# Loading the recurrent layer's first weights and rows into attention memory during the last output projections, and putting its first norm first

## The diff under test

`attend`'s keys, values and queries now live in tiles on the right side of SBUF that outlive it. During its tail, ScalarE's queue loads the three head weights into the keys' tile and the first projection's weights (x_c) into the values' tile; SyncE's queue, behind the last value pages, loads x, the norm's row, the gate weights and the small vectors. `mlstm` uses them where they lie, with semaphores that `attend` raises, and itself loads only the z and o weights and `skip`. On its engines the first norm stands before GpSimd's two multiplications, TensorE turns x after the weights are turned, and the product G is made behind the first tile's x_c projection, in other banks. The decode part of `mlstm` names the same tiles by their new places.

```diff
...
@@ -744,9 +744,8 @@
         UN = GR * HP
         RING = 5
         OWN = 2
-        KT = s.sb("KT", [P, HP, SEQ])
-        QT = [s.sb(f"QT{i}", [P, 512]) for i in range(3)]
-        V = s.sb("V", [P, NT, AW])
+        KT, V = keep["KT_heads"], keep["V_first"]
+        QT = [keep["QT_x"][:, 0:512], keep["QT_x"][:, 512:D], keep["QT_small"][:, :]]
         yA = [s.sb(f"yA{i}", [P, HP, 512]) for i in range(2)]
         yB = s.sb("yB", [P, KC - HP, 512])
         PT = [s.sb(f"PT{i}", [P, 2, 512]) for i in range(3)]
...
@@ -954,6 +955,17 @@
                 for j in range(2):
                     page = sp.value_load(pages[k // 32:k // 32 + 1, 2 * (k % 32) + j:2 * (k % 32) + j + 1], min_val=0, max_val=N_PHYS - 1)
                     sp.dma_start(vpage[slot_of[k]][:, j, :], io["cache_v"][bass.ds(page * P, P), :]).then_inc(vp_in[slot_of[k]], 16)
+            sp.wait_ge(used, USED_ALL)
+            sp.dma_start(keep["QT_x"][:], io["h1"][0:P, :]).then_inc(soon["x"], 16)
+            sp.dma_start(KT[:, 3, 0:D], io["norm_g"][1, :].partition_broadcast(P)).then_inc(soon["g_row"], 16)
+            with nc.allow_non_contiguous_dma(reason="gates are eight wide, convolution weights by channel"):
+                sp.dma_start(QT[2][:, 400:464].rearrange("p (k c) -> p k c", k=KC), io["odd_w_in"][:, 3 * CW:3 * CW + 8].rearrange("(k p) c -> p k c", p=P)).then_inc(soon["gates"], 16)
+                sp.dma_start(QT[2][:, 464:468], io["odd_b_i"].partition_broadcast(P)).then_inc(soon["small"], 16)
+                sp.dma_start(QT[2][:, 468:472], io["odd_b_f"].partition_broadcast(P)).then_inc(soon["small"], 16)
+                sp.dma_start(QT[2][:, 472:480], io["conv_b"].rearrange("(c p) -> p c", p=P)).then_inc(soon["small"], 16)
+                for j in range(4):
+                    sp.dma_start(QT[2][:, 480:512].rearrange("p (k j) -> p k j", k=KC)[:, :, j], io["conv_w"][j, :].rearrange("(c p) -> p c", p=P)).then_inc(soon["small"], 16)
+            sp.dma_start(KT[:, 3, D:2 * D], io["norm_c"].partition_broadcast(P)).then_inc(soon["small"], 16)
 
         @block.gpsimd
         def _(pool):
@@ -1074,6 +1086,10 @@
                 for k, j in scale_at[i]:
                     scale_page(k, j)
             invert(UN - 1)
+            for n, name in enumerate(("w_q", "w_k", "w_v")):
+                act.dma_start(KT[:, n, :].rearrange("p (h c e) -> p h c e", h=CH, c=2), io[name].rearrange("h (c p) e -> p h c e", p=P)).then_inc(soon["heads"], 16)
+            for k in range(KC):
+                act.dma_start(V[:, 2 * k:2 * k + 2, :].rearrange("p t c -> p (t c)"), io["odd_w_in"][k * P:(k + 1) * P, 0:CW]).then_inc(soon["first"], 16)
             for i in range(STEPS, STEPS + TAIL):
                 for e in range(t_end[i], t_end[i + 1]):
                     evacuate(e)
@@ -1416,21 +1432,23 @@
 
     with ExitStack() as st:
         s = Scope(nc, st, "ml")
-        w = s.sb("w", [P, KC, ODD_COLS])
-        wq, wk, wv = (s.sb(n, [P, CH, 2, CD]) for n in ("wq", "wk", "wv"))
-        g_row, ngh, skiph = (s.sb(n, [P, D]) for n in ("g_row", "ngh", "skiph"))
-        cw = s.sb("cw", [P, KC, 4])
-        cb = s.sb("cb", [P, KC])
-        b_if = s.sb("b_if", [P, 2 * CH])
+        heads, w_xc, x, few = keep["KT_heads"], keep["V_first"][:].rearrange("p (k a) c -> p k (a c)", k=KC), keep["QT_x"], keep["QT_small"]
+        wq, wk, wv = (heads[:, i, :].rearrange("p (h c e) -> p h c e", h=CH, c=2) for i in range(3))
+        g_row, ngh = heads[:, 3, 0:D], heads[:, 3, D:2 * D]
+        w_if = few[:, 400:464].rearrange("p (k c) -> p k c", k=KC)
+        b_if, cb = few[:, 464:472], few[:, 472:480]
+        cw = few[:, 480:512].rearrange("p (k j) -> p k j", k=KC)
+        skiph = s.sb("skiph", [P, D], side="right")
+        w_zo = s.sb("w_zo", [P, KC, 2 * CW], side="right")
+        soon = keep["early"]
         bank_stack = st.enter_context(ExitStack())
         bank_scope = Scope(nc, bank_stack, "mb")
         B = [bank_scope.ps(f"B{i}") for i in range(8)]
-        GATES = 3 * CW
         A1 = CD + 1
 
         with ExitStack() as st2:
             s2 = Scope(nc, st2, "mp")
-            x = s2.sb("x", [P, D])
+            s2.taken += list(soon.values())
             xT = s2.sb("xT", [P, KC, P])
             xcT = s2.sb("xcT", [P, KC, P + 3])
             cv = s2.sb("cv", [P, KC, P])
...
@@ -1488,17 +1507,11 @@
 
             @block.sync
             def _(sp):
-                sp.sem_inc(ld["x"], 16 * LEAD)
+                sp.sem_inc(ld["x"], 16 * (LEAD + 1))
                 sp.sem_inc(y_stored, 16 * LEAD)
-                sp.dma_start(x[:], io["h1"][0:P, :]).then_inc(ld["x"], 16)
-                for n, dst in (("w_q", wq), ("w_k", wk)):
-                    sp.dma_start(dst[:], io[n].rearrange("h (c p) e -> p h c e", p=P)).then_inc(w_qk, 16)
-                with nc.allow_non_contiguous_dma(reason="gates are eight wide"):
-                    sp.dma_start(w[:, :, GATES:GATES + 8], io["odd_w_in"][:, GATES:GATES + 8].rearrange("(k p) c -> p k c", p=P)).then_inc(w_gate, 16)
-                for sem, lo, hi in ((w_first, 0, CW), (w_z, CW, 2 * CW), (w_o, 2 * CW, 3 * CW)):
+                for sem, lo in ((w_z, 0), (w_o, CW)):
                     for k in range(KC):
-                        sp.dma_start(w[:, k, lo:hi], io["odd_w_in"][k * P:(k + 1) * P, lo:hi]).then_inc(sem, 16)
-                sp.dma_start(wv[:], io["w_v"].rearrange("h (c p) e -> p h c e", p=P)).then_inc(w_v, 16)
+                        sp.dma_start(w_zo[:, k, lo:lo + CW], io["odd_w_in"][k * P:(k + 1) * P, CW + lo:2 * CW + lo]).then_inc(sem, 16)
 
                 def body(t, first=False, last=False):
                     if not last:
@@ -1534,16 +1547,17 @@
                 pool.wait_ge(const, 7)
                 nc.gpsimd.affine_select(out=sel[:], in_=sel[:], compare_op=ALU.not_equal, fill=1.0, base=0,
                                         pattern=[[-1, CH], [0, P]], channel_multiplier=1).then_inc(const, 1)
-                pool.wait_ge(loads, 16 * 10)
-
-                nc.gpsimd.tensor_tensor(ngh[:], ngh[:], keep["half"][:].to_broadcast([P, D]), ALU.mult).then_inc(const, 1)
-                nc.gpsimd.tensor_tensor(skiph[:], skiph[:], keep["half"][:].to_broadcast([P, D]), ALU.mult).then_inc(const, 1)
 
                 def norm(t):
                     wait_stage(pool, q["xn"], t, back=1)
                     wait_stage(pool, q["msq"], t)
                     nc.gpsimd.tensor_tensor(rstd[:], msq[:], keep["minus_half"][:], ALU.pow).then_inc(q["rstd"], 1)
                 norm(0)
+                pool.wait_ge(loads, 16)
+                pool.wait_ge(soon["small"], 16 * 8)
+
+                nc.gpsimd.tensor_tensor(ngh[:], ngh[:], keep["half"][:].to_broadcast([P, D]), ALU.mult).then_inc(const, 1)
+                nc.gpsimd.tensor_tensor(skiph[:], skiph[:], keep["half"][:].to_broadcast([P, D]), ALU.mult).then_inc(const, 1)
 
                 def body(t, first=False, last=False):
                     if not last:
@@ -1555,15 +1569,7 @@
 
             @block.scalar
             def _(act):
-                act.dma_start(g_row[:], io["norm_g"][1, :].partition_broadcast(P)).then_inc(loads, 16)
-                act.dma_start(ngh[:], io["norm_c"].partition_broadcast(P)).then_inc(loads, 16)
                 act.dma_start(skiph[:], io["skip"].partition_broadcast(P)).then_inc(loads, 16)
-                act.dma_start(b_if[:, 0:CH], io["odd_b_i"].partition_broadcast(P)).then_inc(loads, 16)
-                act.dma_start(b_if[:, CH:2 * CH], io["odd_b_f"].partition_broadcast(P)).then_inc(loads, 16)
-                with nc.allow_non_contiguous_dma(reason="convolution weights by channel"):
-                    act.dma_start(cb[:], io["conv_b"].rearrange("(c p) -> p c", p=P)).then_inc(loads, 16)
-                    for j in range(4):
-                        act.dma_start(cw[:, :, j], io["conv_w"][j, :].rearrange("(c p) -> p c", p=P)).then_inc(loads, 16)
                 begin(act, "ssq a_xT a_xc a_th a_cv0 a_z a_abs a_e a_ln a_o a_u a_kw a_v a_w a_dd a_inter")
 
                 def square(t):
@@ -1577,20 +1583,15 @@
                     for m in range(2):
                         op = nc.scalar.activation(xT[:, 4 * m:4 * m + 4, :], B[4 + m][:].rearrange("p (k n) -> p k n", k=4), ACT.Copy)
                     op.then_inc(q["a_xT"], 1)
+                act.wait_ge(soon["x"], 16)
                 square(0)
-
-                wait_stage(act, q["ssq"], 0)
-                act.wait_ge(wT_turned, 2)
                 for j, dst in enumerate((wqT, wkT)):
+                    act.wait_ge(wT_turned, j + 1)
                     for h in range(CH):
                         op = nc.scalar.activation(dst[h // 2][:, h % 2, :, :], B[4 * j + h][:].rearrange("p (e d) -> p e d", e=2), ACT.Copy)
-                op.then_inc(wT_copied, 1)
-                act.wait_ge(g_made, 1)
-                for h in range(CH):
```

(92 more changed lines are left out.)

## The computation

```python
xn = rmsnorm(h, g)
xc, z, o, ig, fg = _split(xn @ w_in, (C_WIDTH, C_WIDTH, C_WIDTH, C_HEADS, C_HEADS))   # 1024, 1024, 1024, 4, 4
xconv, new_buf = causal_conv(xc, buf, cw, cb)
xconv = jax.nn.silu(xconv)
xh = xconv.reshape(B, L, C_HEADS, C_HEAD_DIM)                                         # 4 heads of 256
q = jnp.einsum('blhd,hde->blhe', xh, wq)
k = jnp.einsum('blhd,hde->blhe', xh, wk)
v = jnp.einsum('blhd,hde->blhe', xc.reshape(B, L, C_HEADS, C_HEAD_DIM), wv)
log_i = ig.astype(F32) + b_i
log_f = jax.nn.log_sigmoid(fg.astype(F32) + b_f)
hc, C, n, m = mlstm_chunkwise(q, k, v, log_i, log_f, C0, n0, m0)
...
y = (jax.nn.sigmoid(o) * hn + skip * xconv) * jax.nn.silu(z)
return (h + y @ w_out).astype(h.dtype), (C, n, m, new_buf)
```

## The kernel as it stood

| | |
|---|---|
| median of 3 | 3478.22 us (3475.65 to 3479.62) |
| span of the profiled execution | 3476.2 us |
| TensorE (PE) busy | 3203.9 us, 92% of the span |
| VectorE (DVE) busy | 2077.2 us, 60% |
| ScalarE (ACT) busy | 1054.1 us, 30% |
| HBM traffic | 130 GB/s over the span |

### One profiled run, no edit

How to read it: one execution, slowest core, us unless ns; L and a number is a source line. 1 busy time by engine, 2 the same in 40 slices (tenths; PEclk the granted TensorE clock), 3 DMA queues, 4 the chain that set the end, 5 groups by cost and what they waited for, 6 DMA issues and landing times. The chain is left out here.

```text
span 3476.2 us, 44460 instructions
## 1 busy us (share of the span) xinstructions
PE 3203.9 (92%) x14057; PEld 1762.4 (51%) x14057; DVE 2077.2 (60%) x3076; ACT 1054.1 (30%) x2538; POOL 152.6 (4%) x280
## 2 busy tenths in 40 slices
PE   2999999999869999999998679999999999995998
PEld 0444444444434433333333257766776677663443
DVE  1688797788757878878886414443444344433334
ACT  1111111111027455556466123232323232322222
POOL 0000000000021100000000100000000000000000
PEclk8999999999969999999999889999999999997999
DMA  5566666666555655646655440000000000005463
GB/s 207 172 188 206 190 198 203 191 204 198 169 173 184 223 160 185 207 139 187 187 170 158 146 159 13 24 12 12 12 23 14 12 12 20 16 7 141 152 208 123
DMA packets 233121, 452.27 MB, mean 130 GB/s; under 512 B 37689, under 2 KB 61241, under 8 KB 231914
## 3 DMA queue, kind: packets, MB, share of 16 engines
q1 hardware_dynamic: 191210, 377.97, 34.6%
q0 software_dynamic: 11424, 38.28, 3.2%
q10 hardware_dynamic: 30320, 34.15, 3.0%
HBM read 394.32 MB, written 55.98 MB: 130 GB/s over the span
## 5 line engine op out<-in xcount | busy, mean ns | idle before, releaser
L524 PE MATMUL ep_PJ<-ep_w,ep_xT 128*128 128x512 f32 x1792 | 782.2, 596 | 10.4 <-ACT ep_xT L384 10.4
L524 PEld LDWEIGHTS ep_PJ<-ep_w,ep_xT 128*128 128x128 f32 x1792 | 338.5, 191 | 419.6 <-issue 413.2
L1819 PE MATMUL mb_B<-ml_w,mp_xT 128*128 128x512 f32 x1024 | 446.4, 594 | 0.0
L445 DVE TENSOR_TENSOR ep_kpage<-ep_kpage,ep_q_bc 128x1024 f32<-128x1024 f32 x256 | 311.3, 1216 | 130.5 <-DMA ep_kpage<-in_cache_k_dram 130.5
L453 DVE TENSOR_REDUCE g_scores<-ep_kpage 128x1024 f32 (+1 forms) x256 | 311.5, 1217 | 11.5 <-DVE ep_kpage L445 3.3
L1819 PEld LDWEIGHTS mb_B<-ml_w,mp_xT 128*128 128x128 f32 x1024 | 192.5, 190 | 229.6 <-issue 229.1
L1160 DVE TENSOR_TENSOR at_acc<-at_acc,at_vpage 128x1024 f32<-128x1024 f32 x240 | 293.8, 1224 | 16.4 <-ACT at_vpage L1063 6.8
L1048 ACT ACTIVATE at_PT<-at_S,g_negc 128x512 f32<-128x512 f32 (+3 forms) x320 | 181.1, 617 | 291.4 <-PE at_S L1263 291.2
L1063 ACT ACTIVATE at_vpage<-at_vpage,g_scores 128x64 f32<-128x64 f32 x1008 | 252.1, 339 | 49.0 <-DMA at_vpage<-in_cache_v_dram 48.9
L1107 DVE TENSOR_REDUCE at_mpart<-at_S 128x2 f32<-128x1024 f32 (+3 forms) x160 | 170.3, 1065 | 137.3 <-PE at_S L1235 88.2
L1832 PE MATMUL mb_B<-mp_xT,ml_w 128*128 128x128 f32 x2048 | 252.0, 290 | 0.0
(11 more groups left out here) (483 smaller groups left out, 3498.5 us busy)
## 6 DMA issues: line engine op xcount, KB each, us to landing
ep_kpage<-in_cache_k_dram SPq DMA_DIRECT2D x512, 256.0 KB, 2.9
at_vpage<-in_cache_v_dram SPq DMA_DIRECT2D x512, 256.0 KB, 2.9
ep_w<-in_even_w_in_dram SPq DMA_DIRECT2D x8, 1796.0 KB, 26.9
ml_w<-in_odd_w_in_dram SPq DMA_DIRECT2D x24, 512.0 KB, 16.3
ep_x<-in_x_prompt_dram SPq DMA_DIRECT2D x16, 512.0 KB
scratch_mix<-ep_mixed SPq DMA_DIRECT2D x16, 512.0 KB, 3.0
at_xh<-in_x_prompt_dram POOLq DMA_DIRECT2D x32, 256.0 KB, 3.4
at_stage<-scratch_mix POOLq DMA_DIRECT2D x32, 256.0 KB, 4.1
```

The source lines that it names most:

```text
L445: nc.vector.tensor_tensor(kpage[i][:], kpage[i][:], q_bc[r][:].unsqueeze(1).to_broadcast([P, 2, AW]), ALU.mult).then_inc(pr[i], 1)
L524: op = nc.tensor.matmul(BANK[name][:], xT[r][:, k, :], w[:, k, COL[name]:COL[name] + 512], start=k == 0, stop=k == KC - 1)
L1819: op = nc.tensor.matmul(B[banks[m]][:], xT[:, k, :], w[:, k, col + 512 * m:col + 512 * m + 512], start=k == 0, stop=k == KC - 1)
```

## On the chip

New time over old: 0.9898, so faster.

The changed kernel took 3442.93 us (median; 3439.54 to 3443.92) against 3477.42 us (3475.65 to 3479.62) for the kernel before, timed beside it: a ratio of 0.9898, with a 95% interval of 0.9886 to 0.991, some 35 us faster. (The kernel before has one execution more here than the three whose median of 3478.22 us stood ahead of the change.)

A forecast was written before the change was run, and what follows sets the result against it. The prediction took TensorE to bound the kernel almost everywhere except at the boundary between the layers, where the change acts. Its terms, 40 - 7 - 3 - 3 - 1 = 26 us gained, gave 3452 us, range 3442 to 3464.

The forecast's parts named there:

- The gates start 40 us sooner: At the recurrent layer's start, the first gate projection was to begin near 1994 instead of 2033.87, 40 us sooner.
- The estimate of 12 us: Engines' start, two sets of transposes, four pairs of bank copies, the turn of x and its copies: 12 us before the gates.
- The product of the query and key weights gives back 7 us: On TensorE the product of weights now stands between two projections: twice 3.62 us, 7 us given back.
- The z and o weights are not waited for: In the recurrent layer, these weights have over 25 us to arrive, so no wait for them was expected.
- Price ahead of the layer, 3 + 3 + 1 us: Attention's end: barrier some 3 us later, loads behind small elements perhaps 2 to 4, seven megabytes beside value pages 1 or 2.
- slower outcome: Combination's loads wait 24.7 us and 12 page pairs land 2.9 us later each: 24 + 35 against 33, some 3504 us; chance 0.06.
- only the vectors held the gates: At the layer's start, small vectors held the gates: 14.79 us of convolution load issue, landing by 2024.48, norm behind GpSimd's multiplications.

## Looking back

### Why the prediction was right in its mechanism and wrong in a size

The prediction had the kernel 26 us faster, at 3452 us in a range of 3442 to 3464. It became about 35 us faster (3442.93 us, a ratio of 0.9898), at the fast edge of that range. Of the 9 us between, 7 are the price that the prediction set for work moved ahead. The terms of its sum, one by one:

- **The gates start 40 us sooner: right.** The gates are the recurrent layer's first projection. They started at 1993.16 us instead of 2033.87, 40.7 us sooner. The estimate of 12 us from the layer's first issues to the gates was measured as 12.2 (1980.96 to 1993.16).
- **The product of the query and key weights gives back 7 us: right.** It used to lie in TensorE's idle time; it stands between two projections now and took twice 3.62 us less their overlap, 6.9 us (2012.57 to 2019.48).
- **The z and o weights are not waited for: right.** TensorE went from the product to the z projection without idle time.
- **Price ahead of the layer, 3 + 3 + 1 us: wrong, it was nil.** This is the step that failed. The gate weights and the convolution weights are loaded in small pieces, of 32 and 4 bytes. The prediction took the times that their issue occupied an engine (6.52 and 14.79 us) from the start of the recurrent layer and moved them as they were to the end of the attention, where they would have kept SyncE busy until 1961 and so held the barrier that ends the attention. There they took 0.43 and 4.83 us, SyncE was through at 1947.5, and the block behind the barrier started no later (1958.31 against 1958.94 us).

**Why those issue times were not a property of the loads.** With the vectors put back at the layer's start, on ScalarE's queue beside 8 MB of z and o weights on SyncE's, the four convolution loads took 25.34 us to issue. With the z and o weights held back until the vectors had landed, and nothing else changed, they took 5.04 us, and the kernel went from 3469.5 to 3453 us. So it is the transfers beside it that stretch the issue of many small elements. The Trainium skill states, in "DMA: Bandwidth & Descriptors", section "Issuing engines are not separate DMA queues", that DMAs started by the scalar, sync or gpsimd engine run on the same 16 DMA engines and interleave. The two runs agree: transfers on SyncE's queue alone made ScalarE's issue five times as long. The same section of the Trainium skill calls the time to initiate a DMA usually small relative to the DMA itself; here the issue took 25.34 us and the traffic was over some 2 us behind its end, and the measurement decides. For the gate weights no run separates the causes; their 0.43 us at the attention's end is a reading only.

**The barrier would have charged a longer issue.** With the small elements issued three times, SyncE's issues ended only 0.45 us ahead of the next block, and VectorE's wait at the barrier grew from 4.56 to 6.86 us; VectorE then waited 1.3 us longer for a load of that block. One trace shows this, and the time of that run (3443.47 us) shows no loss. As far as it goes, the logic of the price was sound, for the barrier and for the loads queued behind; its size was not.

**The seven megabytes beside the value pages** made a page land in 6.3 us instead of 3.3. That is the delay of about 3 us a page that the prediction made a condition of its slower outcome, at 35 us in all. It came, and cost nothing: VectorE waited 2.3 us for pages, its wait for TensorE shrank by as much (12.2 to 9.9 us), and TensorE's output projections took 57.8 us from the first to the last row as before.

**The main cause of the 35 us** is that TensorE no longer stands idle at the start of the recurrent layer: up to the z projection it was idle for 6.9 us instead of 38.0. Its first gate projection starts 40.7 us sooner, of which 6.9 go to the product of weights. Two groups of loads held that start.

The small vectors were the larger: put back alone, they made the kernel some 26.6 us slower than the changed one (3469.5 against 3442.9 us), through ScalarE, whose first square stood behind 25.34 us of DMA issue. In the kernel before they held it through their landing as well, which GpSimd awaited until 2024.48 us. The large weights were the rest: put back alone, 8.8 us (3451.7 us), through TensorE's wait for the key weights. The two add up to 35.4 us, about the whole gain. Seen from the kernel before, the shares are much the same: the kernel with the vectors alone early is 25 us faster than the one before, with the weights alone early 7 us. But they are not two waits in a row. In the kernel before, the weights had been transposed and multiplied by 2016 us and only the vectors held the gates, as the prediction said; with the weights alone early the gates started at 2018.92 instead of 2033.87, and less was in transfer beside the vectors (10 MB moved from 1980 to 2030 us instead of 17). The key weights hold them only once the vectors are early, and the prediction didn't name that second wait.

The order of the first norm and GpSimd's multiplications is worth little once the loads are early: undone alone, the gates came 1.1 us later in the trace, and the time of 3447.0 us has an interval that overlaps that of the changed kernel. x, the norm's row, the gate weights and the new place of the product were not put back by themselves.

What stays open: by which limit in the path from ScalarE's issue to the DMA engines the issue is held. It is not simply held until the transfers beside it end. With the vectors put back it did end with them, but in the kernel before it ended at 1999.81 us, while they went on at 390 GB/s until the vectors had landed. The rows are the four convolution loads' issue there, and the stretch from its end to their landing (busy time of PE, PEld, DVE, ACT and POOL, then TensorE's mean granted clock, the busy share of the DMA engines, and GB/s):

```profile
1985.02:1999.81 14.79, 1.94 (x9) 1.94 (x10) 0.00 (x0) 0.00 (x0) 0.10 (x1) 0.50 1.09 307
1999.81:2024.48 24.67, 12.01 (x57) 10.10 (x55) 0.00 (x0) 7.24 (x14) 0.00 (x0) 0.85 1.05 390
```

### What to carry to other kernels

Before moving a DMA, ask what its issue time consisted of: a long issue of a load of many small pieces says what was in transfer beside it, and elsewhere the same load may cost a fifth. Look at which engine issues it, too: compute that stands behind the issue in the same engine's instructions waits with it, even if it doesn't need the data. And when a stage waits for several loads, price each by putting it back alone, and look at what else the others were doing to it; here the eight small vectors were worth three times the 7 MB of weights.

### What the runs showed of the hardware that was not expected

The same four loads of 4 KB, in single 4-byte elements, took 4.83, 5.04, 14.79 or 25.34 us to issue in four places. The DMA engines moved 184 and 142 GB/s meanwhile at the two short ones, 307 and 357 at the two long ones. Only the pair of 5.04 and 25.34, at the recurrent layer's start without and with the z and o weights beside them, differs in the traffic alone; the others differ in place, and 4.83 in its queue too. And such elements occupy the DMA engines out of proportion: with the z and o weights held back, the engines were 6 to 9 tenths busy from 1985 to 1988.75 us while they moved 4 to 7 GB/s, against some 410 GB/s at 9 tenths for the weights behind them.
